# Hybrid encoder layer on 8 cores: the product of x and dt in the scan moves from VectorE to GpSimd

**Profiler page.** One profiled execution on the slowest core, in us unless ns is written; L12 is line 12 of the kernel. 1 busy time (PEld: TensorE's weight loads), 2 busy tenths in 40 slices (PEclk: granted clock), 3 DMA queues, 4 the chain that ended last, 5 costly groups with the idle time before them and its releaser, 6 DMA issues.

```text
span 1749.7 us, 25994 instructions; the slowest of 8 cores (1734.6 to 1749.7 us)
## 1 busy us (share of the span) xinstructions
PE 1581.5 (90%) x9059; PEld 663.2 (38%) x9059; DVE 918.5 (52%) x1404; ACT 1046.5 (60%) x1419; POOL 163.5 (9%) x178
## 2 busy tenths in 40 slices
PE   4798899887767679999999999998799999999998
PEld 1455455333333312222223322234454444444443
DVE  1355668647887814544542222238655554456544
ACT  0366677434555579999998899972344441354421
POOL 0100010110211100000000000000023320022200
PEclk9799999898899979999999999998889999999999
DMA  9966281231000076332220210018369992487722
GB/s 240 187 204 203 19 102 14 67 83 36 19 19 21 25 244 155 91 111 68 82 72 20 68 38 20 20 26 230 149 103 111 113 108 98 110 81 74 73 73 96
DMA packets 191200, 160.82 MB, mean 92 GB/s; under 512 B 119154, under 2 KB 166898, under 8 KB 190563
## 3 DMA queue, kind: packets, MB, share of 16 engines
q0 software_dynamic: 118608, 40.92, 21.4%
q1 hardware_dynamic: 68308, 114.04, 20.6%
q10 hardware_dynamic: 4160, 4.19, 0.9%
HBM read 171.92 MB, written 28.12 MB: 114 GB/s over the span
## 4 chain that ended last, share of the span: by engine, by line
PE 78%; DVE 8%; ACT 4%; issue 4%; DMA 3%; SPq 1%; another core or an unknown queue 1%; POOL 0%; DVEq 0%; ACTq 0%; POOLq 0%
PE ps L1701 16%; PE ps L1662 9%; PE ps L2209 9%; PE ps L2217 9%; PE ps L2230 9%; PE ps L1709 5%; PE ps L453 4%; PE ps L1034 3%; PE ps L160 3%; DMA wabh<-w_ada 2%; PE ps L1981 2%; PE ps L431 2%; PE ps L415 1%; PE ps L1027 1%; PE ps L1187 1%
## 5 line engine op out<-in xcount | busy, mean ns | idle before, releaser
L1749 ACT ACTIVATE PT<-ps 128x1024 bf16<-128x1024 f32 x512 | 499.4, 1020 | 37.8 <-PE ps L1662 15.0
L1701 PE MATMUL ps<-PT,vA 128*128 128x512 bf16 x1024 | 313.1, 385 | 1.5
L1662 PE MATMUL ps<-qT,kT 64*128 64x512 bf16 x1024 | 200.6, 389 | 5.8 <-DVE y L1448 4.4
L2209 PE MATMUL ps<-h2T,wgb 128*128 128x512 bf16 (+1 forms) x880 | 163.3, 336 | 1.1 <-DVEq L65 1.1
L2217 PE MATMUL ps<-h2T,wub 128*128 128x512 bf16 x704 | 159.0, 379 | 0.0
L2230 PE MATMUL ps<-wfob,actT 128*128 128x512 bf16 x704 | 152.3, 379 | 0.0
L2251 ACT ACTIVATE facc<-facc 128x1024 f32<-128x1024 f32 x44 | 46.5, 1057 | 116.5 <-DVE facc L2270 116.5
L1662 PEld LDWEIGHTS ps<-qT,kT 64*128 64x128 bf16 x1024 | 49.1, 93 | 173.5 <-issue 173.4
L2209 PEld LDWEIGHTS ps<-h2T,wgb 128*128 128x128 bf16 x880 | 76.4, 97 | 89.6 <-issue 1.4
L1701 PEld LDWEIGHTS ps<-PT,vA 128*128 128x128 bf16 x1024 | 59.7, 97 | 114.9 <-issue 114.9
L1709 PE MATMUL ps<-PT,ones_b 128*32 128x512 bf16 x1024 | 102.4, 390 | 0.0
(11 more groups left out here) (340 smaller groups left out, 2285.7 us busy)
## 6 DMA issues: line engine op xcount, KB each, us to landing
wab<-w_ada SPq DMA_DIRECT2D x18, 1024.0 KB, 8.9
xt<-x SPq DMA_DIRECT2D x32, 512.0 KB, 8.6
wgb<-w_ffn_in POOLq DMA_DIRECT2D x44, 256.0 KB, 4.5
wub<-w_ffn_in POOLq DMA_DIRECT2D x44, 256.0 KB, 5.5
r<-erec SPq DMA_DIRECT2D x16, 512.0 KB, 4.1
opx<-x SPq DMA_DIRECT2D x16, 512.0 KB, 6.4
x1s<-x1t SPq DMA_DIRECT2D x16, 512.0 KB, 8.2
xr<-x1s SPq DMA_DIRECT2D x16, 512.0 KB, 3.4
```

The lines of the kernel that those rows point to most:

```text
L1662: ins = pe.matmul(pb[2 * (n % 2) + sub][:, :], lhsT=kT[prt, h, kt * 128:(kt + 1) * 128], rhs=qT[prt, h, qg * 512:(qg + 1) * 512], start=Tr ...
L1701: ins = pe.matmul(bank(sub, u)[:, :], lhsT=vA[:, kt, h * 128:(h + 1) * 128], rhs=PT[i % NPT][:, sub * 512:(sub + 1) * 512], start=kt == 0, ...
L1749: act.activation(out=PT[n % NPT][:], in_=ps[:, b:b + 1024], func=AF.Exp, scale=0.125)._wait_ge(sc_ok.s, sc_ok.at(n)).then_inc(pt_ok.s, 1)
L2209: ins = pe.matmul(pb[k % 2][:, 0:r1 - r0], lhsT=wgb[wj][:, kc, :], rhs=h2T[:, kc, t0 - 1 + r0:t0 - 1 + r1], start=kc == 0, stop=kc == 7)
```

**Old kernel.**

- time, median of 3 runs: 1747.77 us (lowest 1747.21)
- profiled execution, span: 1749.7 us (cores 1734.6 to 1749.7)
- granted TensorE clock, median of each die: 0.961, 0.965
- busy: PE: 1581.5 us, 90%
- busy: ACT: 1046.5 us, 60%
- busy: DVE: 918.5 us, 52%
- busy: POOL: 163.5 us, 9%
- the chain that ended last: PE 78%, DVE 8%, ACT 4%, issue 4%, DMA 3%

**Reference program.**

```python
xs = xbc[..., :SSM_INNER].reshape(b, s, g, r, p)
y_f = ssd_chunked(xs * dt_f[..., None], dt_f * a_f, bm, cm)
y_b = jnp.flip(ssd_chunked(jnp.flip(xs * dt_b[..., None], 1), ...), 1)

def ssd_chunked(xdt, adt, bm, cm):
    ...
    decay_in = jnp.exp(segsum(a))
    cb = jnp.einsum('bclgn,bcsgn->bgcls', cq, bq)
    y_diag = jnp.einsum('bgcls,bgrcls,bcsgrp->bclgrp', cb, decay_in, x)
    decay_st = jnp.exp(a_cs[..., -1:] - a_cs)
    states = jnp.einsum('bcsgn,bgrcs,bcsgrp->bcgrpn', bq, decay_st, x)
    ...
    y_off = jnp.einsum('bclgn,bcgrpn,bgrcl->bclgrp', cq, prev, jnp.exp(a_cs))
    return (y_diag + y_off).reshape(b, s, g * r * p)
```

**Modification.**

`dve_w` no longer makes xdt. GpSimd makes it with the same operands, into the same two buffers, behind the same wait on the output matmuls of two chunks before. It makes the product of chunk 0 after Yb of chunk 1, and that of chunk `ci + 1` at the start of its step `ci`, ahead of Yb of chunk `ci + 2`.

```diff
--- before.py
+++ after.py
@@ -1349,17 +1349,13 @@
         dve.tensor_tensor(out=Yf[:], in0=c.TU.unsqueeze(1).to_broadcast([128, 8, 128]), in1=bc3(aaw[:, 0, ci, :], 8, 128), op=ALU.mult).then_inc(yf_ok.s, 1)
 
     def dve_w(ci):
-        Wm = Wms[ci % 2]; xdt = xdts[ci % 2]
+        Wm = Wms[ci % 2]
         if ci > 0:
             dve.wait_ge(wm.s, wm.at(2 * ci - 1))
         dve.wait_ge(cb_mm.s, cb_mm.at(ci))
         for d, mask in enumerate((c.TU, c.TL)):
             dve.tensor_tensor(out=cbm[:, :, d, :], in0=pb[2][:, 0:256].rearrange("p (g l) -> p g l", l=128), in1=mask.unsqueeze(1).to_broadcast([128, 2, 128]),
                               op=ALU.mult).then_inc(cbm_ok.s, 1)
-        if ci >= 2:
-            dve.wait_ge(yd_mm.s, yd_mm.at(ci - 2))
-        dve.tensor_tensor(out=xdt[:].rearrange("p d (h q) -> p d h q", q=64), in0=x3(x_tok[:, ci, :]).unsqueeze(1).to_broadcast([128, 2, 8, 64]),
-                          in1=dtw[:, :, ci, :].unsqueeze(3).to_broadcast([128, 2, 8, 64]), op=ALU.mult).then_inc(xd.s, 1)
         dve.wait_ge(cbm_ok.s, cbm_ok.at(2 * ci + 1))
         for g in range(2):
             dve.wait_ge(eb_ok.s, eb_ok.at(2 * ci + g))
@@ -1453,6 +1449,13 @@
             pool.wait_ge(seg_mm.s, seg_mm.at(2 * ci - 1))
         pool.tensor_tensor(out=Yb[:], in0=c.TL.unsqueeze(1).to_broadcast([128, 8, 128]), in1=bc3(aaw[:, 1, ci, :], 8, 128), op=ALU.mult).then_inc(yb_ok.s, 1)
 
+    def pool_xd(ci):
+
+        if ci >= 2:
+            pool.wait_ge(yd_mm.s, yd_mm.at(ci - 2))
+        pool.tensor_tensor(out=xdts[ci % 2][:].rearrange("p d (h q) -> p d h q", q=64), in0=x3(x_tok[:, ci, :]).unsqueeze(1).to_broadcast([128, 2, 8, 64]),
+                           in1=dtw[:, :, ci, :].unsqueeze(3).to_broadcast([128, 2, 8, 64]), op=ALU.mult).then_inc(xd.s, 1)
+
     def pool_prog():
         pool.memset(ssmT[:, :, 2048:NQ], 0.0).then_inc(ssz.s, 1)
         pool.memset(epsc[:], EPS).then_inc(eps_ok.s, 1)
@@ -1462,9 +1465,12 @@
                 pool_ent(e)
             if k == 11:
                 pool_yb(1)
+                pool_xd(0)
         pool.wait_ge(p_mm.s, p_mm.at(use[last_k]))
         pool.dma_start(out=wA[:], in_=c.wv[:, :, 0:512]).then_inc(wA_in.s, 16)
         for ci in range(16):
+            if ci + 1 < 16:
+                pool_xd(ci + 1)
             if ci + 2 < 16:
                 pool_yb(ci + 2)
             for e in fsteps[ci]:
```

**Effect.** Slower: a run takes 0.75% more time than it did.

The changed kernel takes 1760.07 us (median of 5 runs, lowest 1757.64) against 1747.77 us: 12 us more. The ratio is 1.0075, 95% interval 1.0059 to 1.0091: slower, and within 2%. One run of each kernel's five was lengthened by a lower clock on one die, and the ratio leaves these two out. The profiled execution took 1759.6 us, with a span of 1758.5 us.

The account below looks back on a forecast made before the run. It took some forward chunks as set by gapless VectorE, others by a ring through VectorE Yf, TensorE, ScalarE and TensorE state. Losses of 1 to 2 us and some 2 us more led to 1750 us, range 1740 to 1762.

Parts of the forecast that it names:

- The relief: Forward half of the scan: VectorE loses 15 products of x and dt, 17 us or 1.0% if VectorE set every chunk.
- the 12 us that were said to be possible: Favourable case: the new product falls into gaps or beside PSUM operations, up to 12 us won, 1736 us.
- GpSimd's hold on Wm: After Yf, the product holds Wm until about 472.6 us, giving back the 1.14 us; sum +0.1 us a chunk.
- the chunk read from the kernel before: Forward chunk in the old timeline: Yf begins at 469.54 us, the product is released just after, at 469.71.
- a few such chunks: Chunks whose output matmuls end earlier: GpSimd precedes Yf, delaying the ring by up to 1.9 us; some 2 us more altogether.
- The sum, +2 us: Whole kernel: the forecast's net loss from the hold on Wm and the few chunks where GpSimd precedes Yf; 1750 us predicted.
- Its two terms, 1 to 2 us and 2 us: Forward half: +0.1 us a chunk gives 1 to 2 us over 15; chunks with GpSimd ahead of Yf add some 2.
- the case that GpSimd wins more often: Strongest way to slower: GpSimd precedes Yf in nearly every chunk, 15 x 1.9 = 28 us, 1776 us, still within 2%.

**Why the sum was too small.**

The main cause of the 12 us is where GpSimd's new product falls, not that it takes 1.90 us and not that VectorE does less. While GpSimd works on it, a VectorE operation with two operands in SBUF stands still, and what is behind it in GpSimd's queue comes late. With GpSimd's product added and VectorE's kept, the kernel was slower by 1.06% (interval 0.53 to 1.58%), the change alone by 0.75%. With VectorE's product left out and nothing put in its place the ratio was 0.999 (0.9978 to 1.0003). With the same product on GpSimd, held back until Yf was done, it was at 1.0043 (1.0026 to 1.0061); held back so and taken out of the queue behind the rotary addition krst, it was at 0.998 (0.9968 to 0.9992).

Yf, VectorE's masked decays, and Yb, GpSimd's, are what TensorE waits for in each chunk before its segment matmuls. Of the 14.2 us that thirteen chunks, each measured from one Yf to the next, gained, mean of the cores:

- 6.8 us are four chunks in which the product had started 0.1 to 1.0 us ahead of Yf (on two cores in one of them it was Yb). Yf itself was held 4.6 us in the four together. With a wait for Yf ahead of the product these four went back to 0.4 us below the kernel before.
- 4.4 us are two chunks in which the product had stood behind krst, which waited 16 us for VectorE, and then came in a pile of four GpSimd operations. TensorE waited for Yb, which the product had put back: 5.62 us on the slowest core, 3.30 before. The two chunks took 38.0 us in the changed kernel, 36.8 with the wait for Yf, and 33.9 with the product taken out of krst's queue as well, behind Yb; 33.5 in the kernel before.
- 3.1 us are spread over seven chunks.

Part of each is TensorE's clock. In one of the four chunks TensorE was idle for 2.95 us in front of the segment matmuls on all eight cores, where it was 0.84 before, and Yf was held 1.4 us. Three cores ran that chunk at a granted clock of 1.00 and took 1.4 us longer than before. Three had 0.89 and took 3.1 us longer, two 0.76 and 4.5 us. On the slowest core, one of those at 0.89, the four segment matmuls behind Yf took 1.69 us more. One segment matmul takes a median of 592 ns and at most 1194 in this kernel, twice as long: the levels of 2.4 and 1.2 GHz.

The prediction, point by point:

- **The relief is worth at most 17 us and will be given back: right as a bound, far too high as a size.** It is worth some 2 us (forward pass 200.6 us without the product, 202.8 with it), and the 12 us that were said to be possible had no sum behind them. The forecast gave it back only to GpSimd's hold on Wm; with the product left out altogether a chunk of 12.48 us stayed at 12.48, so VectorE did not set it.
- **GpSimd's product takes 1.9 us: right,** 1.90 us by the rows where nothing holds it.
- **VectorE stands still beside GpSimd if both operands are in SBUF, and goes on if one is in PSUM: right.** Beside the product the masks cbm, which read PSUM, took their 0.75 us, and the two weights Wm, which read SBUF, 2.42 instead of 1.28 us. The Trainium skill, page "SBUF — State Buffer", section "Who interferes with whom", says that a VectorE instruction with two SBUF inputs contends with a GpSimd instruction that reads SBUF, and that the order of issue decides which of the two blocks. By that rule, the trace agrees: 2.65 us for Yf (1.22 alone) where GpSimd was first, 2.62 us for the product (1.90 alone) where Yf was first.
- **Yf begins before the product, as in the chunk read from the kernel before: wrong in four chunks on nearly all cores, and this step was mis-sized.** The forecast put 2 us on "a few such chunks"; they cost 6.8. The order was read from one chunk, in which Yf was ahead of GpSimd's release, the end of the output matmuls, by 0.17 us. In two of the four chunks the kernel before already had it the other way: the output matmuls ended 0.66 us ahead of Yf on six cores in one, and 0.67 to 1.11 us ahead on all eight in the other. In a third it was 0.07 to 0.77 us. Only in the last did the change itself turn the order: the output matmuls had ended 0.18 us after Yf began, and now GpSimd started 0.33 us before it. There the product, coming behind krst, put Yb back by 1.6 us, Yb now held the sum y (2.34 us for 0.73), and so Hf and Yf came later against the output matmuls. A held Yf was also priced without the clock: in that chunk a hold of 1.4 us cost 1.4, 3.1 or 4.5 us, by core.
- **Missing: GpSimd's own queue.** It works in order, so a product behind krst is as late as krst, and Yb, which TensorE waits for, comes behind that product. That was 4.4 us.
- **The sum, +2 us, was a sixth of what was measured, +12.** Its two terms, 1 to 2 us and 2 us, add up to 3 to 4, still a third at most. The range, 1740 to 1762, had left room for the case that GpSimd wins more often, and the time lay near its upper end. That it lay inside is in part luck, as over 4 of the 12 us came from the queue, which the forecast did not have.

Still open is what makes the granted clock fall. With only the wait for Yf added, one chunk took 16.5 to 16.6 us at 0.71 or 0.72 on all eight cores (13.4 us before, at 0.92 to 1.00). With the queue changed as well it took 16.5 to 16.7 us at that clock on three cores and 13.8 us at 0.91 or more on the other five. A second chunk took 15.7 us at 0.74 on all cores with the wait alone, and 12.5 at 1.00 with the queue changed. So the length of these two goes with the clock, and some 5 us of the step from 1756 to 1743 us lie in them. Whether the new order or chance raised the clock there was not tried apart.

**What to carry to other kernels.**

Before work goes from VectorE to GpSimd, list which VectorE operations have two SBUF operands, see what releases the GpSimd operation, and ask which of them it will meet. Read the order in every chunk and on every core of the old trace, not in one; a margin of a few tenths of a microsecond is not an order, and a wait can make it one. The Trainium skill, page "SBUF — State Buffer", section "Summary: rules for kernel authors", says that the second of the two to issue blocks until the first is done, and to schedule whichever is off the critical path. A wait for Yf ahead of the product makes it the second of the two, and the four chunks of this kernel that it concerns gave their 6.8 us back. Look also at what stands ahead in GpSimd's queue and at what the new operation puts back behind it, and price a delay on the path to TensorE as a range: slower matmuls may follow it.

**What was not expected of the hardware.**

The same idle time cost TensorE different amounts. Behind 2.95 us idle, in one chunk, the first two segment matmuls took 1.10 us on three cores and 2.05 on five; behind 0.86 us idle or less, in a chunk of the kernel with the wait and the changed queue, they took 2.05 us on three cores and 1.10 on five. So the length of the wait just before does not tell the speed by itself. And VectorE and GpSimd, when both had work waiting, took turns: where four GpSimd operations came in a row, a product of 1.90 us took 2.88 behind Yf, Yb took 2.34 behind a Wm, and the two Wm took 3.77 us together instead of 1.28.
